# Layer norm of a convolution: column sums over four folded chunks, a later place for the sums on TensorE, and the affine part on another engine

**Trace summary.** One profiled execution on the slowest core, in us unless ns is written; L12 is line 12 of the kernel. 1 busy time (PEld: TensorE's weight loads), 2 busy tenths in 40 slices (PEclk: granted clock), 3 DMA queues, 4 the chain that ended last, 5 costly groups with the idle time before them and its releaser, 6 DMA issues.

```text
span 3727.4 us, 74653 instructions
## 1 busy us (share of the span) xinstructions
PE 3663.0 (98%) x30526; PEld 3361.0 (90%) x30526; DVE 2618.3 (70%) x3744; ACT 1863.8 (50%) x2379; POOL 0.2 (0%) x4
## 2 busy tenths in 40 slices
PE   9999999999999999999999999999999999999999
PEld 7999988999898889899988888888888988899899
DVE  7799977887745875667776666565675877766564
ACT  5444445445555544467455544444543555454653
POOL 0000000000000000000000000000000000000000
PEclk9999999999999999999999999999999999999999
DMA  6555544435555556544555555555556521135454
GB/s 223 179 179 185 185 147 160 159 125 175 200 180 203 181 181 209 209 151 171 191 179 183 191 182 190 187 186 191 186 179 217 167 79 60 60 125 173 137 194 167
DMA packets 92633, 636.01 MB, mean 171 GB/s; under 512 B 10272, under 2 KB 13728, under 8 KB 18656
## 3 DMA queue, kind: packets, MB, share of 16 engines
q1 hardware_dynamic: 92352, 632.04, 49.6%
HBM read 623.58 MB, written 8.42 MB: 170 GB/s over the span
## 4 chain that ended last, share of the span: by engine, by line
PE 63%; DVE 2%; ACT 1%; issue 1%; DMA 0%; SPq 0%; DVEq 0%; ACTq 0%
PE ps_gemm L356 24%; PE ps_gemm L358 12%; PE ps_gemm L345 10%; PE ps_gemm L342 6%; PE ps_gemm L2209 1%; PE ps_aux L2209 1%; PE ps_gemm L2275 1%; PE ps_aux L2275 1%; PE ps_gemm L2198 1%; PE ps_aux L2381 1%; ACT w_hi L272 1%; DVE ring_r L278 0%; PE ps_aux L1381 0%; DMA ring<-in_rwkv_v 0%; PE ps_aux L2198 0%
## 5 line engine op out<-in xcount | busy, mean ns | idle before, releaser
L278 DVE TENSOR_TENSOR ring_r<-ring,w_hi 128x1024 fp32r<-128x1024 f32 x1156 | 1398.3, 1214 | 887.8 <-ACT w_hi L272 880.2
L272 ACT ACTIVATE w_hi<-ring 128x1024 fp32r<-128x1024 f32 x1155 | 1208.3, 1050 | 1297.5 <-PE ps_gemm L356 663.1
L356 PE MATMUL ps_gemm<-arena_r,w_hi 128*128 128x512 f32 x5568 | 1403.5, 394 | 13.1 <-ACT w_hi L1225 8.2
L356 PEld LDWEIGHTS ps_gemm<-arena_r,w_hi 128*128 128x128 f32 x5568 | 1003.6, 189 | 198.1 <-issue 12.2
L358 PEld LDWEIGHTS ps_gemm<-arena_r,ring_r 128*128 128x128 f32 x5568 | 759.6, 191 | 68.0 <-DVE ring_r L278 14.1
L358 PE MATMUL ps_gemm<-arena_r,ring_r 128*128 128x256 f32 x5568 | 778.0, 283 | 9.9 <-DVE ring_r L278 9.6
L345 PE MATMUL ps_gemm<-arena_r,w_hi 128*128 128x256 f32 (+2 forms) x4896 | 645.1, 284 | 8.7 <-DVE arena L711 2.8
L345 PEld LDWEIGHTS ps_gemm<-arena_r,w_hi 128*128 128x128 f32 (+2 forms) x4896 | 609.4, 190 | 13.3 <-issue 4.0
L345 PE MATMUL ps_gemm<-arena_r,ring_r 128*128 128x256 f32 (+3 forms) x2448 | 348.0, 284 | 7.2 <-DVE ring_r L278 7.1
L345 PEld LDWEIGHTS ps_gemm<-arena_r,ring_r 128*128 128x128 f32 (+3 forms) x2448 | 314.7, 190 | 12.4 <-DVE ring_r L278 10.8
L342 PE MATMUL ps_gemm<-w_hi,arena_r 128*128 128x256 f32 x1856 | 243.8, 284 | 0.0
(11 more groups left out here) (390 smaller groups left out, 2619.2 us busy)
## 6 DMA issues: line engine op xcount, KB each, us to landing
ring<-in_ff SPq DMA_DIRECT2D x128, 1024.0 KB, 4.9
ring<-in_w_out SPq DMA_DIRECT2D x48, 1024.0 KB, 4.9
ring<-in_gate SPq DMA_DIRECT2D x32, 1024.0 KB, 5.0
ring<-in_conv_b SPq DMA_DIRECT2D x16, 1024.0 KB, 5.0
ring<-in_gla_v SPq DMA_DIRECT2D x16, 1024.0 KB, 5.0
ring<-in_conv_z SPq DMA_DIRECT2D x16, 1024.0 KB, 5.0
ring<-in_conv_out SPq DMA_DIRECT2D x16, 1024.0 KB, 5.0
ring<-in_gla_z SPq DMA_DIRECT2D x16, 1024.0 KB, 5.0
```

The lines of the kernel that those rows point to most:

```text
L272: nc.scalar.activation(w_hi[q % 2][:, 0:size], ring[slot][:, part], ACT.Copy).then_inc(hi_ready, 1)
L278: nc.vector.tensor_tensor(ring_lo[slot][:, part], ring[slot][:, part], w_hi[q % 2][:, 0:size].bitcast(F32), ALU.subtract).then_inc(lo_read ...
L356: mm = nc.tensor.matmul(halves, w, r_both[:, :, kk, :], start=q == 0 and k == 0, stop=False)
```

**Timings so far.**

- median of 3 runs: 3734.46 us
- the profiled execution: its own time, its span: 3729.15 us, 3727.4 us
- busy over the span: TensorE, VectorE, ScalarE: 98%, 70%, 50%
- unit 0 of `conv_z` on TensorE: 478.94 to 489.9 us
- starts of three quarters of unit 0 on TensorE (L356): 481.73, 484.53, 487.32 us
- the 64 records of the matmuls by ones (L976, L979): 490.11 to 503.7 us
- granted clock from 460 to 635 us: 1.00

**Reference program.**

```python
u = conv_a * jax.nn.sigmoid(conv_b)
u = causal_depthwise_conv(u, dw_w[l], dw_b[l])
u = jax.nn.silu(layernorm(u, conv_ln_g[l], conv_ln_b[l]))
u = u * jax.nn.silu(conv_z)
y_conv = u @ w_conv_out[l] + b_conv_out[l]
...
def layernorm(x, g, b):
    mu = jnp.mean(xf, axis=-1, keepdims=True)
    var = jnp.mean(jnp.square(xf - mu), axis=-1, keepdims=True)
    y = (xf - mu) * lax.rsqrt(var + EPS)
    return (y * g + b)
```

**Modification.** VectorE adds the 16 chunks of the values, and then those of the squares, down to 4 chunks each, with six additions of 4 chunks by 4 chunks placed between its parts of unit 0. TensorE takes the 4 + 4 matmuls by ones after the second quarter of unit 1. Gain and bias move from VectorE to ScalarE, which for each chunk writes an affine copy into a spare buffer and takes the sigmoid with the same scale and bias; VectorE multiplies the two. The order of these parts among the parts of the units changes on VectorE and ScalarE.

```diff
--- before.py
+++ after.py
@@ -917,7 +917,7 @@
                 dve.wait_ge(chain, linked[0])
             return link
 
-        def layer_norm_silu(buf, gain, bias, scratch, side, gate, gated, taps_done, then, decays):
+        def layer_norm_silu(buf, gain, bias, scratch, spare, side, gate, gated, taps_done, then, decays):
 
             b_sq, b_sums, b_in, b_root, _, b_norm = norm_base
             side = Prod(*side[0], **side[1])
@@ -927,6 +927,8 @@
             two = lambda ap: ap.rearrange("p (a t) -> p a t", a=1).broadcast_to([P, 2, T])
             normed_in = [[0, 1]] + [[u + 1] for u in range(1, side.n - 1)]
             z_pe, z_act, z_dve = decays(alpha)
+            (folded,) = stage_sems("folded")
+            affine = lambda p: slice(2 * (p % 4), 2 * (p % 4) + 2)
             with stage() as block:
                 @block.sync
                 def _(sp):
@@ -940,23 +942,28 @@
                         act.wait_ge(*taps_done(q))
                         nc.scalar.activation(scratch[:, 4 * q:4 * q + 4, :], buf[:, 4 * q:4 * q + 4, :], ACT.Square).then_inc(sq_ready, 1)
                         side.act_part(act, 0, q)
-                    root(act, b_in + 1)
 
                     def sigmoids(u):
                         for p in normed_in[u]:
                             act.wait_ge(normed, b_norm + p + 1)
-                            nc.scalar.activation(scratch[:, 2 * p:2 * p + 2, :], buf[:, 2 * p:2 * p + 2, :], ACT.Sigmoid).then_inc(root_done, 1)
+                            for c in range(2):
+                                g, b = vcol(gain, 2 * p + c), vcol(bias, 2 * p + c)
+                                nc.scalar.activation(spare[:, 2 * (p % 4) + c, :], buf[:, 2 * p + c, :], ACT.Identity, bias=b, scale=g)
+                                x = nc.scalar.activation(scratch[:, 2 * p + c, :], buf[:, 2 * p + c, :], ACT.Sigmoid, bias=b, scale=g)
+                            x.then_inc(root_done, 1)
 
                     def rounded(q):
                         act.wait_ge(split_in, gated.made0 + q + 1)
                         nc.scalar.activation(gated.hi(q), gated.raw(q), ACT.Copy).then_inc(split_hi, 1)
                     for u in range(1, side.n):
                         side.act_part(act, u, 0)
+                        side.act_part(act, u, 1)
+                        if u == 1:
+                            root(act, b_in + 1)
+                        side.act_part(act, u, 2)
                         sigmoids(u - 1)
-                        side.act_part(act, u, 1)
                         if u % 2 and u > 2:
                             rounded((u - 3) // 2)
-                        side.act_part(act, u, 2)
                         side.act_part(act, u, 3)
                     alpha.act_part(act, 0, 0)
                     alpha.act_part(act, 0, 1)
@@ -971,14 +978,16 @@
                 @block.tensor
                 def _(pe):
                     side.pe_unit(pe, 0)
-                    for c in range(DC):
-                        pe.wait_ge(*taps_done(c // 4))
-                        nc.tensor.matmul(psa[:, 1, 0:T], ones[:, :], buf[:, c, :], start=c == 0, stop=c == DC - 1)
-                    for c in range(DC):
-                        pe.wait_ge(sq_ready, b_sq + c // 4 + 1)
-                        mm = nc.tensor.matmul(psa[:, 0, 0:T], ones[:, :], scratch[:, c, :], start=c == 0, stop=c == DC - 1)
+                    for q in range(2):
+                        side.pe_quarter(pe, 1, q)
+                    pe.wait_ge(folded, 6)
+                    for bank, x in ((1, spare), (0, scratch)):
+                        for c in range(4):
+                            mm = nc.tensor.matmul(psa[:, bank, 0:T], ones[:, :], x[:, c, :], start=c == 0, stop=c == 3)
                     mm.then_inc(sums_done, 1)
-                    for u in range(1, side.n):
+                    for q in range(2, 4):
+                        side.pe_quarter(pe, 1, q)
+                    for u in range(2, side.n):
                         side.pe_unit(pe, u)
                     alpha.pe_unit(pe, 0)
                     conv_out.pe_unit(pe, 0)
@@ -998,35 +1007,66 @@
                     def remainder(q):
                         dve.wait_ge(split_hi, gated.split0 + q + 1)
                         v.tensor_tensor(gated.lo(q), gated.raw(q), gated.hi(q).bitcast(F32), ALU.subtract).then_inc(split_done, 1)
+
+                    def fold(out, x, y):
+                        v.tensor_tensor(out, x, y, ALU.add).then_inc(folded, 1)
+
+                    def scaled(p):
+                        x = buf[:, 2 * p:2 * p + 2, :]
+                        link(v.tensor_tensor(x, x, two(var), ALU.mult))
+
+                    def centred(p):
+                        x = buf[:, 2 * p:2 * p + 2, :]
+                        v.tensor_tensor(x, x, two(mean), ALU.subtract).then_inc(normed, 1)
+
+                    def swished(p):
+                        dve.wait_ge(root_done, b_root + p + 2)
+                        return v.tensor_tensor(buf[:, 2 * p:2 * p + 2, :], spare[:, affine(p), :], scratch[:, 2 * p:2 * p + 2, :], ALU.mult)
+                    side.dve_part(dve, 0, 0)
                     dve.wait_ge(*taps_done(3))
-                    side.dve_unit(dve, 0)
+                    fold(spare[:, 0:4, :], buf[:, 0:4, :], buf[:, 4:8, :])
+                    side.dve_part(dve, 0, 1)
+                    fold(spare[:, 4:8, :], buf[:, 8:12, :], buf[:, 12:16, :])
+                    side.dve_part(dve, 0, 2)
+                    dve.wait_ge(folded, 2)
+                    fold(spare[:, 0:4, :], spare[:, 0:4, :], spare[:, 4:8, :])
+                    side.dve_part(dve, 0, 3)
+                    dve.wait_ge(sq_ready, b_sq + 4)
+                    fold(scratch[:, 0:4, :], scratch[:, 0:4, :], scratch[:, 4:8, :])
+                    fold(scratch[:, 8:12, :], scratch[:, 8:12, :], scratch[:, 12:16, :])
+                    dve.wait_ge(folded, 5)
+                    fold(scratch[:, 0:4, :], scratch[:, 0:4, :], scratch[:, 8:12, :])
+                    side.dve_part(dve, 1, 0)
                     dve.wait_ge(sums_done, b_sums + 1)
                     link(v.tensor_scalar(mean, psa[:, 1, 0:T], 1.0 / D, None, ALU.mult))
                     link(v.tensor_tensor(sq, mean, mean, ALU.mult))
                     link(v.tensor_scalar(var, psa[:, 0, 0:T], 1.0 / D, EPS, ALU.mult, ALU.add))
                     v.tensor_tensor(var, var, sq, ALU.subtract).then_inc(root_in, 1)
+                    side.dve_part(dve, 1, 1)
                     dve.wait_ge(root_done, b_root + 1)
                     link(v.reciprocal(var, var))
                     link(v.tensor_tensor(mean, mean, var, ALU.mult))
-                    for u in range(side.n - 1):
-                        for p in normed_in[u]:
-                            x = buf[:, 2 * p:2 * p + 2, :]
-                            link(v.tensor_tensor(x, x, two(var), ALU.mult))
-                            link(v.tensor_tensor(x, x, two(mean), ALU.subtract))
-                            for c in (2 * p, 2 * p + 1):
-                                y = v.tensor_scalar(buf[:, c, :], buf[:, c, :], vcol(gain, c), vcol(bias, c), ALU.mult, ALU.add)
-                            y.then_inc(normed, 1)
-                        for part in range(4):
-                            side.dve_part(dve, u + 1, part)
-                            if part == 1 and u % 2 == 0 and u > 1:
-                                remainder((u - 2) // 2)
-                        for p in normed_in[u]:
-                            x = buf[:, 2 * p:2 * p + 2, :]
-                            dve.wait_ge(root_done, b_root + p + 2)
-                            y = v.tensor_tensor(x, x, scratch[:, 2 * p:2 * p + 2, :], ALU.mult)
+                    for u in range(1, side.n):
+                        if u > 1:
+                            side.dve_part(dve, u, 0)
+                        for p in normed_in[u - 1]:
+                            scaled(p)
+                        if u > 1:
+                            side.dve_part(dve, u, 1)
+                        for p in normed_in[u - 1]:
+                            centred(p)
+                        side.dve_part(dve, u, 2)
+                        if u % 2 and u > 2:
+                            remainder((u - 3) // 2)
+                        if u > 1:
+                            side.dve_part(dve, u, 3)
+                        for p in normed_in[u - 1]:
+                            y = swished(p)
                         link(y)
-                        if u % 2 == 1 or u == side.n - 2:
-                            gate_quarter((u + 1) // 2 if u == side.n - 2 else u // 2)
+                        if u == 1:
+                            side.dve_part(dve, u, 3)
+                        if u % 2 == 0 or u == side.n - 1:
+                            gate_quarter(u // 2 if u == side.n - 1 else (u - 1) // 2)
                     for part in range(4):
```

(2 more changed lines are left out.)

**Estimate beforehand.** TensorE was taken to bound the norm's stage. Terms: 7.6 us gained on matmuls by ones, 2.4 lost to waits, 4.4 gained in later units, 9.6 us in sum; forecast 3725 us, range 3719 to 3731 us.

**Effect.** The kernel needs nearly the same time, 0.44% more.

The kernel after takes 3750.11 us (median of 6 runs, 3745.0 to 3752.93) against 3735.26 us before (6 runs): ratio 1.0044, 95% interval 1.0033 to 1.0054. It is slower by about 15 us, where 9.6 us of gain were forecast. The profiled executions, 3749.16 us against 3729.15 us, lie 20 us apart, since the one of before is at the low end of its range.

What follows compares the result with a forecast made beforehand.

Steps and rivals of the forecast that it cites:

- All on TensorE's path to the end: Norm's stage: claimed that the whole sum of 9.6 us saved there lies on TensorE's path and shortens the kernel.
- The matmuls by ones: Norm's stage on TensorE: 16 of 64 records stay, 3.4 us of 13.6, so 10.2 us leave; net of waiting 7.6 us.
- the folds: VectorE's six additions of 1.22 us, three in unit 0's slack, the others ending near 498.2 us; TensorE waits about 2.6 us.
- The waits in units 1 and 2: About 2.1 us before a remainder and some 2.9 us before a rounding; with the old 2.6 us wait, 2.4 us lost.
- The eight activations: ScalarE activations of 0.42 us each, standing ahead of a rounding and delaying it by some 2.9 us.
- The later units: VectorE sheds 0.8 us of affine work per pair, so four other waits, 4.4 us together, should all but vanish.
- The feared reloading of ScalarE's table: Rival: ScalarE reloads its table between affine and sigmoid, delaying every unit's roundings; some 3750 us; chance of slower 0.06.

**Why the prediction was wrong.**

**The main cause lies outside the stage that was changed.** Forecast were 3725 us, 9.6 us less than before; measured were 3750.11 us, 15 us more. By dropping 24 fp32 matmuls the change shortened TensorE's program by 96 instructions. TensorE's code is loaded in pieces of 256 instructions (it arrives in packets of 16.4 KB, one for every 256 in the scan, and the long stalls stand 2048 instructions apart, 8 times 256), and every piece behind the change now begins 96 instructions further into the code. In the scan of block 3, which is written out pass by pass with 2045 instructions each, one piece now consists almost wholly of short 64 by 64 matmuls: in the trace after, TensorE is through 256 instructions in 2.1 to 2.2 us and then stands for 3.0 to 3.5 us, in seven of the eight passes, where the quickest piece before lasted 3.2 us and no stall within the scan was over 0.8 us. The stalls are 22.7 us. Behind each the granted clock drops, 0.96 in the mean of a pass against 1.00, and the loss in this stretch comes to 28.5 us. Shown from both sides: with 96 idle instructions (semaphore increments that nothing waits for) at the head of TensorE's program the changed kernel has none of the long stalls and takes 3737.87 us, of which 7.4 us are the idle instructions themselves; and the kernel before with 160 idle instructions at the head (96 less is 160 more, counted in 256s) has seven such stalls, of 21.2 us together by the waits for issue, and takes 3775.15 us, of which 17.2 us are the idle instructions.

What in the loading takes so long is not settled. In the trace after, a packet of code starts at 3029.73 us and lasts 1.0 us, and TensorE goes on at 3032.14 us. That packet starts 3.2 us after TensorE entered the piece that it has just used up, a microsecond after it ran out at 3028.7 us; the other six stalls have the same order, with TensorE going on 1.3 to 1.5 us behind the packet's end each time. So the next piece seems to be asked for late, and a piece that is used up in 2.2 us cannot hide it; why the packet comes so late no run here tells.

**"All on TensorE's path to the end" is the step that failed.** The forecast took every microsecond saved in the stage to reach the end, and counted only the stage. The size of the program was not among its terms, though the change itself gives it (24 matmuls fewer, four records each); in its place the runs show 28.5 us lost in a far stage. The 9.6 us were too much for the stage as well, as the next points say, but by the traces that is 8 us of the error and the scan 28.5.

**The matmuls by ones: right, and better than forecast.** For the eight matmuls by ones that are left, forecast were 3.4 us of matmuls and 2.6 us of waiting for the folds; measured 3.4 and 1.65 us. With the late remainder of before also out of the way, TensorE was 11.7 us ahead at 502.5 us.

**The waits in units 1 and 2: right in place, too small in size.** Forecast were 2.1 us of waiting for a remainder and 2.9 us for a rounding, 5.0 together; measured 1.64 and 3.48 us, and then 1.6 us more, because the matmuls behind the second wait ran at half the clock: TensorE's lead fell by 7.0 us, from 11.7 to 4.7. The eight activations were priced at 0.42 us by one of the same size on the statistics; with gain and bias read per channel they start 0.49 us apart and are 0.58 us long, and the load of the sigmoid table falls between the first and the second:

```profile
508.09 0.60 ACT L951 ACTIVATE arena<-arena,vecs 128x256 f32<-128x256 f32 x1 [4.07 <-DVE arena L1020]
508.69 1.28 ACT L952 ACT_TABLE_LOAD   x1
509.99 0.60 ACT L952 ACTIVATE arena<-arena,vecs 128x256 f32<-128x256 f32 x1
510.50 0.58 ACT L951 ACTIVATE arena<-arena,vecs 128x256 f32<-128x256 f32 x1
...
513.45 1.04 ACT L272 ACTIVATE w_hi<-ring 128x1024 fp32r<-128x1024 f32 x1
```

From 508.09 to 513.45 us ScalarE rounds nothing. With the rounding put ahead of the activations TensorE still waited 2.82 us one quarter later, so moving that one rounding does not cure it. The Trainium skill, page "ScalarE: Activation LUTs", section "What ACT_TABLE_LOAD costs", gives 186 ns and 0.833 ns per element (256 here), 93 ns more for each operand per channel, an overlap of 93 ns between neighbours, and 1283 ns for a table load: an estimate of 585 ns for one of these and 492 ns from start to start. The trace agrees (0.58 and 0.49 us, 1.28 us).

**The later units: right.** 4.4 us of old waits were to vanish; from 517.7 to 579.0 us the kernel gained 3.7 us.

**The end of the stage stood at nothing in the forecast.** In the small unit of the alpha product and at the start of the output product 6.7 us went back (from 8.4 to 1.7 us ahead): 0.8 us where a rounding of weights stands behind the activations and the rounding of the result, 1.5 us for a remainder (1.3 before), and TensorE at half clock in two stretches. In sum the stage gained 1.7 us by the traces where 9.6 us were forecast.

The second of these stretches, 3.2 us, cannot be put down to the new norm. It falls on 16 matmuls of 16 rows and the eight matmuls behind them, here in the profiled execution before, in the kernel after, and in the kernel before with 160 idle instructions ahead, which has the old norm:

```profile
609.46 3.72 PE L1601 MATMUL ps_aux<-arena 16*128 16x256 f32 x16
613.10 2.12 PE L356 MATMUL ps_gemm<-arena_r,w_hi 128*128 128x512 f32 x8
```

```profile
604.62 4.89 PE L1641 MATMUL ps_aux<-arena 16*128 16x256 f32 x16
609.44 3.78 PE L356 MATMUL ps_gemm<-arena_r,w_hi 128*128 128x512 f32 x8
```

```profile
627.62 4.12 PE L1604 MATMUL ps_aux<-arena 16*128 16x256 f32 x16
631.67 3.78 PE L359 MATMUL ps_gemm<-arena_r,w_hi 128*128 128x512 f32 x8
```

The old norm lost 3.3 us there too, and another 1.7 us at half clock behind its longest wait. Against that execution the new norm's stage comes out some 6 us better by an estimate (the 1.7 us and the 4.4 that the old norm lost there from 480 to 642 us in sum) and not 1.7: the profiled execution before, at the low end of its range, had been spared both.

**The feared reloading of ScalarE's table did not happen.** From 500 to 600 us there is one load for the sigmoid and 32 activations of the new kind. The time that was named for that case, 3750 us, is the time that was measured, for another reason: that is chance.

**What remains of the idea.** Less the cost of its 96 idle instructions, the changed kernel at the old placement is 3730.4 us, 4.8 us under before; with the rounding in unit 1 put ahead as well, 3728.2 us, 7 us under. Both are estimates that take the 7.4 us at the start to reach the end whole, and with intervals of about 0.1% on either side the first is near the limit of what these runs can tell. A gain was not measured: as they ran, the two took 3737.87 and 3735.62 us.

**What to carry to other kernels.**

In a long program, adding or removing instructions anywhere moves all later code against the pieces in which it is loaded; if a far stage that the change doesn't touch slows down, look there for idle time with "issue" as its releaser, count the instructions between the stalls, and test it by putting idle instructions ahead. Before such a change is judged by its own stage, price what its change in the instruction count does to the stages that use up their code fastest, and judge the idea with the old placement restored. Before a clock that falls is put down to a change, see whether it falls at the same instructions in another execution of the old code. And price an activation by one with the same operands: with gain and bias per channel it was 0.58 us long, where the one that it was priced by took 0.42.

**What the runs showed of the hardware.**

- Code that runs straight on, without a branch, can stall an engine: 256 of TensorE's instructions went by in 2.1 to 2.2 us, and the next waited 3.0 to 3.5 us. In the passes of the scan before the change, none of these pieces of 256 took less than 3.2 us, and no stall was over 0.8 us; in the kernel after, pieces of 3.1 us passed without one.
- An instruction that only increments a semaphore is 51 ns long in TensorE's records, but in a row they start 0.15 us apart: 96 of them from 0.8 us on delayed the first matmul from 8.16 to 15.60 us, 160 of them to 25.38 us.
- TensorE's clock fell from 2.4 to 1.2 GHz during or right behind waits of 3.0 to 3.5 us. Behind a wait of 2.6 us it fell in one execution of the old norm (eight matmuls of 2.0 us then took 3.58) and not in another. It also fell without a wait: in four of the five kernels profiled, in or right behind the same 16 matmuls of 16 rows, in which the trace shows TensorE busy throughout (0.57 from 606 to 614 us in the kernel after), and in the fifth, the kernel before, it did not; what decides it stays open.
